# Three joints of a two-layer hybrid backbone: interleaved token tiles, earlier k rows of the first head, and a gate between state steps

### What is the reference?

```python
def mixer_c(h, C0, n0, m0, w_in, b_if, w_out):            # second layer
    proj = h @ w_in                                       # q, k, v, o, z, gate rows
    ...
    gp = gp.astype(f32).reshape(bsz, L, 2, 2, H_C) + b_if.astype(f32)
    for d in range(2):                                    # forward and backward
        hd, Cd, nd, md = mlstm_chunkwise(fl(q), fl(k), fl(v), fl(gp[:, :, d, 0]), fl(gp[:, :, d, 1]), ...)
        hsum = hsum + fl(hd)
    y = jax.nn.sigmoid(o) * hsum.astype(h.dtype) * jax.nn.silu(z)
    return y @ w_out, ...

def mlstm_chunkwise(q, k, v, i_pre, f_pre, C0, n0, m0):   # per chunk of 128 tokens
    def step(carry, xs):
        qc, kc, vc, ic, lfc = xs                          # lfc: log_sigmoid of the forget gate
        b = jnp.cumsum(lfc, axis=-1)
        dmat = jnp.where(mask, b[..., :, None] - b[..., None, :] + ic[..., None, :], -jnp.inf)
        ...
        s = jnp.einsum('bhtd,bhsd->bhts', qc, kc) * jnp.exp(dmat - m_row[..., None])
        num = s @ vc + w_inter * (qc @ C)
        ...
        C_new = decay * C + jnp.einsum('bhs,bhsd,bhsv->bhdv', wk, kc, vc)

def run_trunk(x, cond, ...):
    for l in range(DEPTH):                                # layer 0: mixer_ab, layer 1: mixer_c
        h = rms_norm(x, g_pre[l]) * (1.0 + scale) + shift
        y = mixer(h)                                      # ends in y @ w_out, 2048 -> 1024
        x = x + gate * rms_norm(y, g_post[l])
```

### Which lines change?

The diff touches three joints.

In both output projections a third half tile, with raw and split places of its own, is interleaved with tiles 0 and 1: they run some row blocks, the third runs the same ones alone, and so on (`first_products`, `alone`). In the second projection the first six row blocks of tiles 0 and 1 run already between and after state steps 6, 7 and 8 of the last head; their weights and y tiles are loaded and split during the last head, and VectorE takes over the low halves that GpSimd made there. In the first projection VectorE takes over the first two y splits of GpSimd.

At the start of the mLSTM the gate rows are moved ahead of the small vectors, the value weights of the first head are loaded earlier, and VectorE's splits of weights stand at other points of the forget-gate work. The k projection of the second job list comes ahead of the turning of the gate rows, the exponentials of ScalarE behind the q copy, and the weighing of the k rows ahead of the exponents.

In the last head the last gate is done in two parts (`gate_z`, `gate_o`) between the state steps 5 to 8, and the gate of the head before moves from the end of its list into the next one.

```diff
         ch.link(dve.reciprocal(S, S))
+        if between:
+            between("inverted")
         ch.link(dve.tensor_tensor(S, S, E, ALU.mult))
         ch.link(dve.tensor_tensor(S2, S, S, ALU.mult))
         ch.link(dve.tensor_scalar(E, S2, 1.0 / 17, None, ALU.mult))
         for m in range(7, 0, -1):
             ch.link(dve.scalar_tensor_tensor(E, E, 1.0 / (2 * m + 1), S2, ALU.add, ALU.mult))
-            if between:
-                between(m)
+        if between:
+            between("summed")
...
+            sp.wait_ge(tf_ready, KC)
+            for c in range(2):
+                third_load(sp, 0, c)
...
             wo_load(sp, 0, 0, 4)
+            third_load(sp, 0, 2)
...
-            store_y(KC - 2)
             for c in range(4):
                 wo_split_lo(pool, 0, 0, c)
-            for n in range(2):
-                y_split_lo(pool, 0, n, 0)
+            store_y(KC - 2)
             store_y(KC - 1)
...
+            for n in range(2):
+                y_split_lo(dve, 0, n, 0)
...
+            if k % 4 == 3:
+                ins.then_inc(y_used, 1)
...
+        def first_products(pe, k0, k1):
+
+            if l and k0 == 0:
+                pe.wait_ge(mlstm_evacuated, 8 * H)
+            for k in range(k0, k1):
+                if k % 2 == 0:
+                    wo_split(pe, l, 0, k // 2)
+                for n in range(2):
+                    products(pe, n, k)
+
+        def alone(pe, k0, k1):
+            for k in range(k0, k1):
+                products(pe, 2, k)
...
-            if l:
-                wo_split_lo(pool, l, 0, 0)
-                for n in range(2):
-                    y_split_lo(pool, l, n, 0)
-                for c in range(1, 4):
-                    wo_split_lo(pool, l, 0, c)
...
-            for n in range(2, NS):
+                first_products(pe, 6, 12)
+                alone(pe, 0, 12)
+            else:
+                first_products(pe, 0, 8)
+                alone(pe, 0, 8)
+                first_products(pe, 8, 12)
+                alone(pe, 8, 12)
+            first_products(pe, 12, 16)
+            alone(pe, 12, 16)
...
+            w_load(sp, *pair(0, 3), tile_source(0, 3))
             sp.wait_ge(cleared, 1)
+            sp.wait_ge(rows_sb, 1)
...
+                if not qkv:
+                    for c in range(EARLY):
+                        wo_load(sp, 1, 0, c)
+                    for n in range(2):
+                        y_load(sp, 1, n, 0)
...
+            sp.wait_ge(y_out, 16 * 6)
+            wo_load(sp, 1, 0, 2)
...
+            sp.wait_ge(num_done, 9 * H)
             for c in range(3):
-                sp.wait_ge(y_out, 16 * (2 * c + 2))
-                for n in range(2):
-                    y_load(sp, 1, n, c)
-                wo_load(sp, 1, 0, 2 * c + 1)
-                wo_load(sp, 1, 0, 2 * c + 2)
-            wo_load(sp, 1, 0, KC - 1)
+                third_load(sp, 1, c)
...
                 job(0)
                 if ml and not post:
+                    job(1)
                     gates_to_tokens()
                 if ml:
                     k_and_scores(h, q, post, range(0, 3))
-                job(1)
+                if not ml or post:
+                    job(1)
...
-                    steps(6, 7, 8)
+                    steps(6)
+                    last_outputs["first_products"](pe, 0, 2)
+                    steps(7)
+                    last_outputs["first_products"](pe, 2, 4)
+                    steps(8)
+                    last_outputs["first_products"](pe, 4, 6)
...
-                if ml and not post:
-                    act.wait_ge(args_ready, 1)
-                    act.activation(WI[:], WI[:], ACT.Exp).then_inc(exps_ready, 1)
-                    act.activation(E[:], S2[:], ACT.Exp, scale=-1.0).then_inc(exps_ready, 1)
-                    act.activation(WK[:], WK[:], ACT.Exp).then_inc(exps_ready, 1)
-                    act.activation(DR[:], DR[:], ACT.Exp).then_inc(exps_ready, 1)
...
                     if n == 0 and ml and not post:
+                        act.wait_ge(args_ready, 1)
+                        act.activation(WI[:], WI[:], ACT.Exp).then_inc(exps_ready, 1)
+                        act.activation(E[:], S2[:], ACT.Exp, scale=-1.0).then_inc(exps_ready, 1)
+                        act.activation(WK[:], WK[:], ACT.Exp).then_inc(exps_ready, 1)
+                        act.activation(DR[:], DR[:], ACT.Exp).then_inc(exps_ready, 1)
+                    if n == 1 and ml and not post:
                         weights(h, 1 - p)
                     if qkv and ml and n == 6:
                         weights(j, p)
+                    if not qkv and n == 4:
+                        for c in range(EARLY):
+                            wo_split_hi(act, 1, 0, c)
+                        for t in range(2):
+                            y_split_hi(act, 1, t, 0)
...
+                between("added")
...
-                dve.wait_ge(dec_in, 16)
...
+            def weigh_k(h, with_decay=True):
                 ch.link(dve.tensor_copy(TK[:], TOK[:, :, :, ds(h, 1), :].rearrange("p q d h c -> p q (d h) c")))
-                ch.link(dve.tensor_copy(DC[:], DEC[:, :, ds(h, 1), :].rearrange("p d h c -> p (d h) c")))
+                if with_decay:
+                    decay_of(h)
...
-            def gate(j, b):
+            def gate_z(j, b):
                 dve.wait_ge(evacuated, before(j, 6 + 2 * b))
                 g = G[:, b * T:(b + 1) * T]
                 ch.link(dve.scalar_tensor_tensor(g, TZ[:], 1.0, g, ALU.add, ALU.mult))
+
+            def gate_o(b):
+                g = G[:, b * T:(b + 1) * T]
                 dve.scalar_tensor_tensor(g, TO[:], 1.0, g, ALU.add, ALU.mult).then_inc(g_ready, 1)
...
                 if not ml:
-                    forget_gates(lambda m: split(2) if m == 6 else split(3) if m == 2 else None)
-                    split(4)
+                    split(2)
+                    forget_gates(lambda at: split({"inverted": 3, "summed": 4, "added": 5}[at]))
                 elif qkv:
-                    split(1)
+                    if post:
+                        split(1)
+                    else:
+                        token_scalars()
+                    weigh_k(h, post)
+                    split(2)
                     if not post:
-                        token_scalars()
                         exponents(h, q)
                         dve.memset(V[1][:, :, DV:DV1].rearrange("p t o -> p (t o)"), 1.0).then_inc(ones_ready, 1)
-                    weigh_k(h)
-                    split(2)
+                        dve.wait_ge(dec_in, 16)
+                        decay_of(h)
                     weigh_scores(h, q)
                     split(3)
...
-                    gate(j, 1)
+                    if not (isinstance(j, int) and j == H - 1):
+                        gate(j, 1)
                 else:
+                    weigh_k(h)
                     split(5)
-                    weigh_k(h)
+                    gate(h, 1)
                     weigh_scores(h, q)
                     finish_y(h - 1)
                     steps(0)
                     split(6)
+                    wo_split_lo(dve, 1, 0, 0)
                     steps(1, 2)
                     split(7)
+                    wo_split_lo(dve, 1, 0, 1)
                     gate(j, 0)
                     steps(3, 4)
-                    steps(5, 6)
-                    gate(j, 1)
-                    steps(7, 8)
+                    for t in range(2):
+                        y_split_lo(dve, 1, t, 0)
+                    steps(5)
+                    gate_z(j, 1)
+                    steps(6)
+                    wo_split_lo(dve, 1, 0, 2)
+                    steps(7)
+                    for t in range(2):
+                        y_split_lo(dve, 1, t, 1)
+                    gate_o(1)
+                    steps(8)
+                    wo_split_lo(dve, 1, 0, 3)
+                    wo_split_lo(dve, 1, 0, 4)
+                    for t in range(2):
+                        y_split_lo(dve, 1, t, 2)
 
```

More of the change, by code:

```diff
@@ L184, in build, with wo_place @@
     NS = 2 * NT
-    WO = [sb(f"w_out_half_{b}", [P, KC, 2, 2 * DH], F32R, at=[(zone, h_at)[b]]) for b in range(2)]
-    WORAW = [sb(f"w_out_raw_{b}", [P, KC, 2, 2 * DH], at=[(zone, h_at)[b]]) for b in range(2)]
+    EARLY = 2
+    def wo_place(l, b, c):
+        if l and c < EARLY:
+            b = 1 - b
+        return (zone, h_at)[b] + c * 8 * D
+    WO = [[[sb(f"w_out_{l}_{b}_{c}", [P, 2, 2 * DH], F32R, at=[wo_place(l, b, c)]) for c in range(KC)]
+           for b in range(2)] for l in range(2)]
+    WORAW = [[[sb(f"w_out_raw_{l}_{b}_{c}", [P, 2 * DH], at=[wo_place(l, b, c) + 4 * D]) for c in range(KC)]
+              for b in range(2)] for l in range(2)]
+    first_at = [h_at + EARLY * 8 * D]
+    YF = sb("y_first", [P, 2, 2, 4, P], F32R, at=list(first_at))
+    YFRAW = sb("y_first_raw", [P, 2, 2, 4, P], at=first_at)
```

(57 more changed lines are left out.)

91 lines of the change are left out of this document (60 added, 31 removed).

### What did one profiled run look like?

How to read it: one execution, slowest core, us unless ns; L and a number is a source line. 1 busy time by engine, 2 the same in 40 slices (tenths; PEclk the granted TensorE clock), 3 DMA queues, 4 the chain that set the end, 5 groups by cost and what they waited for, 6 DMA issues and landing times.

```text
span 2130.6 us, 28303 instructions
## 1 busy us (share of the span) xinstructions
PE 2035.5 (96%) x11724; PEld 1902.5 (89%) x11724; DVE 1057.0 (50%) x1612; ACT 649.8 (30%) x823; POOL 142.6 (7%) x119
## 2 busy tenths in 40 slices
PE   5999999999989999699999999999999999989998
PEld 4999999899978888699999999999999999877886
DVE  4688886535363475742534334343343433544343
ACT  5677773222224453121211111121121111123332
POOL 0031332000010010000000000000000000010001
PEclk8999999999999999899999999999999999999999
DMA  7211214442246553131220322203122121325554
GB/s 279 75 56 51 71 55 120 137 166 79 72 124 180 161 164 100 33 116 35 80 68 21 111 36 91 57 24 113 40 80 59 64 79 32 75 95 161 166 175 136
DMA packets 215145, 204.61 MB, mean 96 GB/s; under 512 B 13202, under 2 KB 186874, under 8 KB 213874
## 3 DMA queue, kind: packets, MB, share of 16 engines
q1 hardware_dynamic: 210994, 190.52, 29.3%
q0 software_dynamic: 3680, 12.29, 1.6%
q10 hardware_dynamic: 352, 0.10, 0.0%
HBM read 172.14 MB, written 30.59 MB: 95 GB/s over the span
## 4 chain that ended last, share of the span: by engine, by line
PE 75%; issue 9%; DVE 6%; POOL 3%; DMA 3%; ACT 3%; SPq 0%; ACTq 0%; POOLq 0%; DVEq 0%
PE psum_groups L126 36%; PE psum_groups L1172 17%; PE psum_groups L1697 8%; PE psum_groups L1678 3%; PE psum_extra L1669 3%; PE psum_groups L1680 2%; POOL tanh_then_state L532 2%; PE psum_groups L894 1%; DMA w_raw<-in_w_in_e 1%; POOL mixed_y L537 1%; PE psum_groups L143 1%; PE psum_groups L884 1%; PE psum_groups L1638 1%; PE psum_extra L908 1%; DVE butterfly L986 1%
## 5 line engine op out<-in xcount | busy, mean ns | idle before, releaser
L126 PE MATMUL psum_groups<-h_hi,w_hi 128*128 128x384 f32 x1896 | 453.0, 347 | 15.6 <-DVE h_lo L443 6.2
L126 PE MATMUL psum_groups<-h_lo,w_hi 128*128 128x384 f32 x1896 | 437.1, 338 | 0.0
L126 PE MATMUL psum_groups<-h_hi,w_lo 128*128 128x384 f32 x1896 | 436.5, 338 | 0.0
L126 PEld LDWEIGHTS psum_groups<-h_hi,w_hi 128*128 128x128 f32 x1896 | 341.9, 190 | 26.2 <-issue 16.8
L1172 PE MATMUL psum_groups<-w_out_half,y_tile_hi 128*128 128x512 f32 x1088 | 341.8, 394 | 2.5 <-DVE y_tile_lo L238 1.6
L126 PEld LDWEIGHTS psum_groups<-h_lo,w_hi 128*128 128x128 f32 x1896 | 343.4, 190 | 0.0
L126 PEld LDWEIGHTS psum_groups<-h_hi,w_lo 128*128 128x128 f32 x1896 | 342.4, 189 | 0.0
L1172 PEld LDWEIGHTS psum_groups<-w_out_half,y_tile_hi 128*128 128x128 f32 x1088 | 204.8, 188 | 49.2 <-DVE w_out_half L255 3.3
L1172 PE MATMUL psum_groups<-w_out_half,y_tile_lo 128*128 128x512 f32 x544 | 213.9, 393 | 0.0
L1947 DVE SCALAR_TENSOR_TENSOR state<-state,head_decay,psum_extra 128x257 f32<-128x257 f32 x112 | 54.1, 483 | 296.4 <-PE psum_groups L1680 294.4
L1697 PE MATMUL psum_groups<-w_hi,h_hi 128*128 128x256 f32 x576 | 165.5, 287 | 16.8 <-DVE w_lo L111 15.3
(11 more groups left out here) (302 smaller groups left out, 2380.5 us busy)
## 6 DMA issues: line engine op xcount, KB each, us to landing
y_tile_raw<-y_scratch SPq DMA_DIRECT2D x136, 256.0 KB, 2.9
w_raw<-in_w_in_o SPq DMA_DIRECT2D x65, 512.0 KB, 4.5
w_raw<-in_w_in_e SPq DMA_DIRECT2D x32, 512.0 KB, 4.1
w_mod_rest<-in_w_mod SPq DMA_DIRECT2D x4, 4096.0 KB, 15.1
y_scratch<-mixed_y POOLq DMA_DIRECT2D x16, 576.0 KB, 3.7
decay_matrix<-gate_rows SPq DMA_DIRECT2D x8, 1152.0 KB, 8.0
q_carry<-gate_rows SPq DMA_DIRECT2D x8, 1152.0 KB, 6.4
y_scratch<-out_gate SPq DMA_DIRECT2D x8, 1152.0 KB, 5.2
```

Of the source, the lines that this page charges most:

```text
L126: ins = pe.matmul(PS[:, group, j, 0:JW], w[:, slot, k * P:(k + 1) * P], h(k0 + k)[:, j * JW:(j + 1) * JW], start=start and k == 0 and m == ...
```

### How fast was the old version?

| | |
|---|---|
| median of 3 runs | 2131.48 us (2128.47 to 2134.15) |
| profiled execution | 2132.18 us, span 2130.6 us |
| TensorE, VectorE, ScalarE, GpSimd busy | 96%, 50%, 30%, 7% of the span |
| chain that ended last | TensorE 75%, issue 9%, VectorE 6%, GpSimd 3%, DMA 3%, ScalarE 3% |
| TensorE busy from 847 to 880 us (33 us) | 16.47 us, granted clock 0.81 |
| TensorE busy from 1903 to 1923 us (20 us) | 10.48 us, granted clock 0.83 |
| TensorE busy from 1000 to 1900 us (900 us) | 890.46 us, granted clock 1.00 |

### What was expected?

The prediction took TensorE, busy 96% of the span, to set the time; gains of 15, 8 and 2 us sum to 25 us, less 2 us for lost clock, giving 2108 us, range 2100 to 2119.

### Faster or slower?

The kernel now needs 1.5% less time.

After the change the kernel takes 2096.36 us (median of 4 runs, 2094.5 to 2099.53), against 2131.68 us before on the same chip (4 runs, 2128.47 to 2134.15). The ratio is 0.9846, 95% interval 0.9833 to 0.9858. That is 35 us less by the medians and 33 by the ratio, where 23 were forecast. The profiled execution took 2094.5 us, its span 2092.9.

The account below looks back on a forecast made before the run.

Parts of the forecast that it names:

- three such places: Where TensorE waits and the change can win: head of the second layer, end of the last head, first layer's projection.
- 8.2 us for 13: Start of the second layer: forecast gain of 15 us, less 2 us for clock lost after the new wait.
- a new wait: Start of the second layer: TensorE idles 6 to 9 us for the second value half, split only behind exponents and scores.
- The exponentials, feared as late: Strongest way to the other side: late exponentials give a TensorE idle of over 15 us, time about 2138 us.
- The loss of 2 us behind the new wait: Start of the second layer: 2 us of clock lost after the new wait, taken off the 25 us sum.
- about 11 us: Second layer: k projection ahead of turning the gate rows brings the token-scalar copy forward from 929.8 us by this much.
- The 15 us of its sum: Start of the second layer: net stage gain from earlier value splits and the k projection moved ahead.
- the 2.6 from 24.6 to 22: Second layer, token-scalar copy to split: took 24.6 us, estimated at 22 us without the wait for the k projection.
- counted 8 us: End of the last head: products of the last projection fill TensorE's waits, the gate is cut in two; 8 us gain.
- forecast at 2 us: First layer's projection: the third tile covers a wait of 1.65 us and a shorter one; 2 us gain.

### Why was the prediction right in direction and missed in size?

**What made the kernel faster.** TensorE bounds the kernel, and the change took waits, and work at a low clock behind them, from it in four places: 8.2 us at the end of the Fourier phase, 3.2 in the first projection, 8.2 at the start of the second layer, and 11.7 (with 3.2 more just ahead) at the last head and the second projection. Three parts of the change carry this: the early value splits (12.6 us more without them, which is more than the 8.2 us that their stage gains), the products of the last projection between the last state steps (2106.53 us without them, 8.9 more), and the order of GpSimd's work in the Fourier phase (7.7 us when it alone is put into the kernel before).

**The step that failed.** The forecast said "there are three such places" where TensorE waits and the change can win. There is a fourth, worth 8.2 us, and it is what the range did not hold: without this gain the kernel would have stood near 2104.5 us, inside it. (A small fifth, 3.2 us at the last head's k rows, was not named either.) The diff moves one store of GpSimd from ahead of four weight subtractions to behind them. The forecast does not mention it: GpSimd was 7% busy, and the wait of TensorE that hangs on it named VectorE. Before, the store waited 32.43 us for its data, the subtractions therefore ran from 581.95 to 591.41 us, and VectorE, whose two butterflies of 128x1024 began at 583.60, needed 10.04 us for them instead of 2.36. TensorE then waited 7.45 us (1.46 after), and the work behind the wait took 6.16 us at a mean granted clock of 0.64 instead of 4.01 at 1.00, the clock being at its lower level of 1.2 GHz for part of it: 6.0 and 2.1 us. With only this order moved in the kernel before, the time fell from 2129.89 to 2122.26 us (ratio 0.9964, 0.995 to 0.9978); in the changed kernel with only the store put back, the butterfly took 8.90 us again and the piece was 6.7 us longer (the time was 2101.76 us, 4 us more, which its interval does not tell from none). Of the 11.5 us by which the forecast of 23 fell short of the 34.6 in the traces, 8.2 lie here; the rest is the last head (3.7 and 3.2 too little) and the third tile (1.2 too little), less 4.8 us too much at the start of the second layer. That these last four come to only 3.3 us is luck: errors of both signs cancel.

The trace shows the contention as a long instruction and not as a wait: a first butterfly of 8.90 us beside a second of 1.21 us of the same shape, ending just behind GpSimd's last subtraction. The Trainium skill, page "SBUF — State Buffer", section "SBUF: two separate sides", says that VectorE and GpSimd share a port pair as "an exclusive lock, not a bandwidth split", which holds, among others, for a VectorE operation with two SBUF inputs against a GpSimd operation that reads SBUF. The traces agree: the first butterfly, with two inputs in SBUF, was held for 8.90 us instead of 1.21, while two state updates of the last head that read PSUM took 0.99 us together with GpSimd busy beside them, as long as without it (1.00).

**The start of the second layer: 8.2 us for 13.** The waits came as told. The wait of 15.3 us for the first value half shrank to 1.2; a new wait followed, forecast at 6 to 9 us and measured at 7.26; from the token-scalar copy (VectorE's copy of the turned gate rows, on which the rest of the stage hangs) to the split behind it 22 us were forecast and 22.35 measured. The exponentials, feared as late, were done at 905.4, ahead of the copy. The loss of 2 us behind the new wait was there as well: 3.85 us at a granted clock of 0.50.

The step that failed here is that the k projection, moved ahead of the turning of the gate rows, would bring the copy forward by "about 11 us". From the first gate product the copy came after 108.57 us before and after 102.98 now, 5.6 us earlier, and the moved projection is no part of that gain. It takes 14.2 us itself (from the copy of the q tile to that of the k tile), out of 19.7 that were freed ahead of it: 14.1 by the vanished wait, 2.0 by a shorter one for a weight half, and the remaining 3.6 in work that ran at a higher granted clock (a mean of 0.98 for 0.89 up to the turning). Leaving it where it was would not have freed the 11 us either, since the copy also needs the exponentials: 11 us earlier it would have come 97.6 us after the first gate product, and the exponentials end after 98.6. They ended after 93.1 before; now a weight split inside the forget-gate work waits 5.28 us for ScalarE's high half. The forecast set neither the projection's own time nor the end of the exponentials against its 11 us. The 15 us of its sum are also more than the two terms it names, 11 us and the 2.6 from 24.6 to 22, which make 13.6; measured are 5.6 and 2.6.

Two runs that undo one part each say whose gain it is. With the k projection put back behind the turning of the gate rows the time was 2098.33 us, no measurable difference: TensorE then waited 11.72 us for the exponentials in its place, and the copy came 1.3 us earlier. With the value halves split late again it was 2109.66 us, 12.6 more. So the early splits drive this stage. By difference (8.2 less 12.6), an estimate, the rest of the change at this place would have cost some 4 us without them; that was not run.

**The end of the last head: 11.7 us for 8.** The mechanism was right, and its size was set too low. The forecast named two waits (6.3 and 1.7 us), shorter ones and a lower clock, expected the first part of the gate to delay a step by about 2 us, and counted 8 us without showing that sum. In the changed kernel this delay costs nothing, because the products now standing between the steps (the fills) cover it; with the products put back behind the last step, TensorE waits 2.07 us at that step, where it waited 1.17 before. The six row blocks, 36 matmuls at 0.23 us, are 8.4 us in three fills, state step 7 starts right behind one at 1881.19, and from 1860 to 1960 us TensorE is busy for 99.99 us of 100 at a granted clock of 1.00. All waits are gone, 9.5 us with the shorter ones of 1.17 and 0.37, and with them the lower clock (a mean of 0.83 over the 20 us in which they lay); TensorE's busy time in this piece is 2.2 us less. Some of it is again GpSimd, which made low halves at this place before: the two parts of the gate took 3.54 and 2.31 us beside it and take 1.36 and 1.35 now that VectorE makes these halves itself. What that alone is worth was not run; with the products put back and the rest as changed, the longest wait was 2.76 us instead of 6.30.

**The third tile in the first projection** was forecast at 2 us, and the piece gained 3.2: the waits of 1.65 and 0.85 us are gone from the trace. No run isolated the third tile from the splits that moved with it.

**What stays open.** The wait of 3.60 us at the start of the last head's k rows is gone since the gate of the head before moved behind their weighing, and the piece is 3.2 us shorter. With that gate put back the trace showed both again, but the time, 2096.32 us, did not differ by what its interval resolves (3.5 us either way).

### What carries over to other kernels?

Where a diff reorders work on a nearly idle engine, look what runs beside that work on VectorE: one moved GpSimd line was worth 7.7 us here, and its cost stood in the profile before as an instruction of 8.90 us next to its twin of 1.21. When work is moved into a gap, take the moved work's own time off what the gap frees, and look when the other inputs of the next step are ready, before promising that anything behind it comes forward. Independent products between the steps of a serial chain hid all of its short waits here, and the clock loss behind them: each fill of 12 matmuls is 2.8 us, and the longest wait without them was 2.76.

### What did the runs show of the hardware?

VectorE was not let in between GpSimd's back-to-back subtractions at the end of the Fourier phase: its butterfly began at 583.60 and ended at about 592.5, and GpSimd's four instructions ran through in 9.46 us, 2.37 each. After the change three of them ran with VectorE idle and took 2.35 each; the first, begun while a split of VectorE still ran, took 2.95. So the butterfly paid for all of it. At the last head of the kernel before, the two engines took turns instead:

```profile
1907.12 2.34 POOL L255 TENSOR_TENSOR w_out_half<-w_out_raw,w_out_half 128x1024 fp32r<-128x1024 f32 x1 [984.16 <-ACT w_out_half L250]
1909.44 4.72 POOL L238 TENSOR_TENSOR y_tile_lo<-y_tile_raw,y_tile_hi 128x512 fp32r<-128x512 f32 x2
```

```profile
1907.14 3.54 DVE L1971 SCALAR_TENSOR_TENSOR out_gate<-z_tanh,out_gate 128x1152 f32<-128x1152 f32 x1
1910.72 2.31 DVE L1972 SCALAR_TENSOR_TENSOR out_gate<-o_tanh,out_gate 128x1152 f32<-128x1152 f32 x1
1912.95 0.99 DVE L1947 SCALAR_TENSOR_TENSOR state<-state,head_decay,psum_extra 128x257 f32<-128x257 f32 x2
```

The first gate operation ended at 1910.68, 1.2 us behind GpSimd's subtraction (1909.46), where such an operation alone takes 1.36; and GpSimd's two y splits took 2.36 us each beside the second one, against 1.26 us for one at 598.83. When the waiting engine gets in between two instructions of the other was not settled here.
